# The softmax division of the banded and memory heads, moved from the probabilities to the gate

## The edit

In groups A and C VectorE no longer multiplies the probabilities: they are turned as they come from the exponential. The reciprocal sums stay one column for each unit of 128 queries. Four slots' columns are spread over the 64 channels of a head by TensorE: each column, broadcast to 64, is the stationary operand, and the 128 by 128 identity is the moving one, so that one bank of PSUM of 128 by 512 holds for every channel the reciprocals of the queries. That is 8 matmuls for a half phase. VectorE multiplies this bank into the gate, in a new operation, and then, as before, the values' bank into the gate. The bank used for it is the fourth score buffer, so A and C have three score buffers instead of four, like B. Group B keeps its way.

```diff
--- before.py
+++ after.py
@@ -1109,7 +1109,7 @@
     NG = len(PLANS[0])
     EARLY = 13 if kind == "B" else 1
     COPIES = {"B": 4, "A": 4, "C": 0}[kind]
-    NS = 3 if kind == "B" else 4
+    NS = 3
 
     TAIL = 18 if kind == "B" else 4
     kinds_v = {"A": ["v1"], "B": ["v16", "v4", "v1"], "C": ["v1"]}[kind]
@@ -1157,11 +1157,13 @@
     y_stored = [sem("y_stored0"), buf.last_stored if kind == "C" else sem("y_stored1")]
     mask_loaded = sem("mask_loaded") if prev else None
     scores_ready, max_ready, sums_ready = sem("scores_ready"), sem("max_ready"), sem("sums_ready")
-    weighted, turned, turned_copied = sem("weighted"), sem("turned"), sem("turned_copied")
+    weighted = sem("weighted") if kind == "B" else None
+    turned, turned_copied = sem("turned"), sem("turned_copied")
     values_done = sem("values_done")
     bank_read = sem("bank_read")
     coef_ready = sem("coef_ready")
-    step, exps_ready = sem("step"), sem("exps_ready")
+    widened, gate_scaled = (sem("widened"), sem("gate_scaled")) if kind != "B" else (None, None)
+    step, exps_ready = (sem("step"), sem("exps_ready")) if kind != "C" else (None, None)
     if kind == "B":
         kept, y_ready, shifted = sem("kept"), sem("y_ready"), sem("shifted")
         spread, gathered, spread_back, gathered_back = sem("spread"), sem("gathered"), sem("spread_back"), sem("gathered_back")
@@ -1338,17 +1340,14 @@
             if kind == "B" and slot == 12:
                 ge(pe, natural_copied, 4 * number(phase))
             if prev and isinstance(h, int) and h + s == 0 and slot < NS:
-                if slot < prev.NS:
-                    pe.wait_ge(prev.max_ready, prev.TOTAL - prev.NS + 1 + slot)
-                if slot == 3 and prev.kind == "B":
-                    pe.wait_ge(prev.coef_ready, prev.phases)
+                pe.wait_ge(prev.max_ready, prev.TOTAL - prev.NS + 1 + slot)
             ge(pe, max_ready, n - NS + 1)
             keys_hi, keys_lo = later_keys if kind == "A" and h >= 3 else (k_hi, k_lo)
             if kind == "C":
                 keys_hi, keys_lo = (k[:, h * NMEM:(h + 1) * NMEM] for k in (k_hi, k_lo))
             for j in range(2):
                 u = FLAT[s][2 * slot + j]
-                out = ps_s[:, slot % NS, j, 2 * P - u.keys:]
+                out = ps_s[:, n % NS, j, 2 * P - u.keys:]
                 w = queries_of(q, u, {"B": None, "A": s, "C": number(phase) % 3}[kind])
                 nc.tensor.matmul(out, w, keys_of(keys_hi, u), start=True, stop=False)
                 last = nc.tensor.matmul(out, w, keys_of(keys_lo, u), start=False, stop=True)
@@ -1414,7 +1413,7 @@
         def turn(phase, e):
             h, s = phase
             p = number(phase)
-            pe.wait_ge(weighted, p * NP + e + 1)
+            pe.wait_ge(weighted if kind == "B" else sums_ready, p * NP + e + 1)
             if prev and isinstance(p, int) and p == 0 and e < 2:
                 pe.wait_ge(prev.turned_copied, prev.TOTAL + e - 1)
             ge(pe, turned_copied, p * NP + e - 1)
@@ -1424,13 +1423,32 @@
                     last = nc.tensor.transpose(ps_t[:, e % 2, j, at * P:(at + 1) * P],
                                                probs[:, s, 2 * e + j, at * P:(at + 1) * P], ident[:])
             last.then_inc(turned, 1)
-        return named(scores=scores, exchange=exchange, turn=turn, times_values=times_values)
+
+        def widen(phase, e):
+
+            if kind == "B" or e % 4 != 1:
+                return
+            p, s, c = number(phase), phase[1], e // 4
+            n = p * NC + c
+            pe.wait_ge(coef_ready, p + 1 + (kind == "A"))
+            if n:
+                pe.wait_ge(gate_scaled, n)
+            elif prev.kind == "B":
+                pe.wait_ge(prev.coef_ready, prev.phases)
+            else:
+                pe.wait_ge(prev.gate_scaled, prev.phases * NC)
+            for i in range(4):
+                for j in range(2):
+                    u = FLAT[s][2 * (4 * c + i) + j]
+                    last = nc.tensor.matmul(place_of(ps_x[j * HD:(j + 1) * HD, :], u), coef[:, s, u.column:u.column + 1].broadcast_to([P, HD]),
+                                            ident[:], start=i == 0, stop=i == 3, skip_group_check=True)
+            last.then_inc(widened, 1)
+        return named(scores=scores, exchange=exchange, turn=turn, widen=widen, times_values=times_values)
 
     def vector_parts(dve):
         if kind == "A":
             nc.vector.tensor_scalar(sink[:, 1, :], sink[:, 0, :], -1.0, None, ALU.mult).then_inc(coef_ready, 1)
             dve.wait_ge(coef_ready, 1)
-        C1 = 1 if kind == "A" else 0
 
         def scores(phase, slot):
             h, s = phase
@@ -1453,7 +1471,7 @@
                 a = 2 * P - u.keys
                 start = sink_now[:, s, 1:2] if kind == "A" else 3e38
                 last = nc.vector.tensor_tensor_reduce(
-                    out=probs[:, s, 2 * slot + j, a:], in0=ps_s[:, slot % NS, j, a:], in1=masks[u.kind][:, a:],
+                    out=probs[:, s, 2 * slot + j, a:], in0=ps_s[:, n % NS, j, a:], in1=masks[u.kind][:, a:],
                     scale=-SCALE, scalar=start, op0=ALU.add, op1=ALU.min,
                     accum_out=stat[:, s, 0, u.column:u.column + 1])
             last.then_inc(max_ready, 1)
@@ -1534,10 +1552,12 @@
                                      mybir.AxisListType.X).then_inc(coef_ready, 1)
 
         def scale(phase, e):
+            if kind != "B":
+                return
             h, s = phase
             p = number(phase)
             if e == 0:
-                dve.wait_ge(coef_ready, p + 1 + C1)
+                dve.wait_ge(coef_ready, p + 1)
             for j in range(2):
                 u = FLAT[s][2 * e + j]
                 place = probs[:, s, 2 * e + j, 2 * P - u.keys:]
@@ -1577,25 +1597,38 @@
                     far[of * HD:(of + 1) * HD, :, :, g * HD + 32 * c:g * HD + 32 * c + 32], ALU.add)
             return last
 
+        def views(bank, s, c):
+
+            if kind == "C":
+                return bank, gate[:, s, c * CHUNK:(c + 1) * CHUNK]
+            by = gate[:, s, :].rearrange("p (r a) -> p r a", a=HD)[:, :, 32 * c:32 * c + 32]
+            return bank.rearrange("p (u r a) -> p u r a", u=4, a=32), by.rearrange("p (u r) a -> p u r a", u=4)
+
+        def scale_gate(phase, e):
+
+            if kind == "B" or e % 4 != 2:
+                return
+            h, s = phase
+            n = number(phase) * NC + e // 4
+            dve.wait_ge(widened, n + 1)
+            dve.wait_ge(gate_loaded[s], 32 * h + 32)
+            of, by = views(ps_x, s, e // 4)
+            nc.vector.tensor_tensor(by, of, by, ALU.mult).then_inc(gate_scaled, 1)
+
         def finish_bank(phase, d, c):
 
             h, s = phase
             p = number(phase)
             n = p * NC + c
             dve.wait_ge(values_done, p * NP + d + 1)
-            dve.wait_ge(gate_loaded[s], 32 * h + 32)
-            bank = ps_o[:, (MERGED + c) % 2, :]
-            if kind == "C":
-                by = gate[:, s, c * CHUNK:(c + 1) * CHUNK]
-            else:
-                by = gate[:, s, :].rearrange("p (r a) -> p r a", a=HD)[:, :, 32 * c:32 * c + 32]
-                bank = bank.rearrange("p (u r a) -> p u r a", u=4, a=32)
-                by = by.rearrange("p (u r) a -> p u r a", u=4)
             if kind == "B":
+                dve.wait_ge(gate_loaded[s], 32 * h + 32)
                 dve.wait_ge(kept, p * MERGED + MERGED)
                 ge(dve, y_ready, n)
                 add_far(c, 0)
             else:
+                dve.wait_ge(gate_scaled, n + 1)
+                bank, by = views(ps_o[:, (MERGED + c) % 2, :], s, c)
                 nc.vector.tensor_tensor(by, bank, by, ALU.mult).then_inc(bank_read, 1)
 
         def gated(phase, d):
@@ -1607,7 +1640,7 @@
             dve.wait_ge(bank_read, number(phase) * NC + c + 1)
             by = gate[:, s, :].rearrange("p (u r a) -> p u r a", u=4, a=HD)[:, :, :, 32 * c:32 * c + 32]
             nc.vector.tensor_tensor(by, summed.rearrange("p u (r a) -> p u r a", a=32), by, ALU.mult).then_inc(y_ready, 1)
-        return named(scores=scores, exchange=exchange if kind == "B" else inverse, scale=scale, finish=finish, finish_rest=finish_rest, gated=gated, copy_queries=copy_queries)
+        return named(scores=scores, exchange=exchange if kind == "B" else inverse, scale=scale, scale_gate=scale_gate, finish=finish, finish_rest=finish_rest, gated=gated, copy_queries=copy_queries)
 
     def scalar_parts(act):
 
@@ -1676,7 +1709,7 @@
 
     return named(
         kind=kind, heads=heads, phases=2 * heads, NP=NP, NS=NS, TAIL=TAIL, EARLY=EARLY, TOTAL=TOTAL,
-        scores_ready=scores_ready, values_done=values_done, max_ready=max_ready, turned=turned,
+        gate_scaled=gate_scaled, scores_ready=scores_ready, values_done=values_done, max_ready=max_ready, turned=turned,
         turned_copied=turned_copied, bank_read=bank_read, coef_ready=coef_ready, done_sem=done_sem, y_stored=y_stored,
```

(4 more changed lines are left out.)

## The program it belongs to

```python
def banded_attention(q, k, v, max_dist, sink):
    ...
    s = jnp.where(mask[:, None, None], s, -jnp.inf)
    m = jnp.max(s, axis=-1)
    if sink is not None:
        sink_b = sink.astype(jnp.float32)[None, None, :, :, None]
        m = jnp.maximum(m, sink_b)
    p = jnp.exp(s - m[..., None])
    denom = jnp.sum(p, axis=-1)
    if sink is not None:
        denom = denom + jnp.exp(sink_b - m)
    o = jnp.einsum('nbhgqk,nbkhd->nbqhgd', p, vw.astype(jnp.float32))
    o = o / jnp.moveaxis(denom, -1, 2)[..., None]
    ...

def reference(x, mem, pre_norm, w_in, sink_a, mem_norm, w_mem_kv, w_out, post_norm):
        ...
        proj = jnp.einsum('bsd,de->bse', u, w_in[l])
        qa, ka, va, ga, qb, kb, vb, gb, qc, gc = jnp.split(proj, IN_SPLITS, axis=-1)
        ...
        oa, _ = banded_attention(qa * scale, ka, va, A_WINDOW - 1, sink)
        ...
        # group B: three dilations, combined by their softmax denominators
        ...
        sc = jnp.einsum('bshd,bmhd->bhsm', qc * scale, mk,
                        preferred_element_type=jnp.float32)
        pc = jax.nn.softmax(sc, axis=-1)
        oc = jnp.einsum('bhsm,bmhd->bshd', pc, mv.astype(jnp.float32))
        ...
        y = jnp.concatenate([oa * jax.nn.silu(ga), ob * jax.nn.silu(gb),
                             oc * jax.nn.silu(gc)], axis=-1)
        y = jnp.einsum('bse,ed->bsd', y, w_out[l])
        h = h + rms_norm(y, post_norm[l])
```

## The kernel as it stood

| | us |
|---|---|
| median of 3 runs | 2164.6 |
| lowest, highest | 2164.4, 2168.8 |
| the profiled execution, from its first to its last instruction | 2163.3 |
| PE busy | 2054.7 (95%) |
| DVE busy | 1557.3 (72%) |
| ACT busy | 1351.1 (62%) |
| mean granted TensorE clock | 0.973 |

### Profiler output for the unedited kernel

How to read it: one execution, slowest core, us unless ns; L and a number is a source line. 1 busy time by engine, 2 the same in 40 slices (tenths; PEclk the granted TensorE clock), 3 DMA queues, 4 the chain that set the end, 5 groups by cost and what they waited for, 6 DMA issues and landing times. The chain is left out here.

```text
span 2163.3 us, 39340 instructions
## 1 busy us (share of the span) xinstructions
PE 2054.7 (95%) x12892; PEld 1717.7 (79%) x12892; DVE 1557.3 (72%) x4410; ACT 1351.1 (62%) x3520; POOL 114.9 (5%) x116
## 2 busy tenths in 40 slices
PE   5999899999999999999899999999899998999998
PEld 4787678888888888888777887888778887788886
DVE  6564674546664574446588989989799997888887
ACT  6454454544555464343699979989689998533333
POOL 1232310000000000002000000000000000000000
PEclk7999999999999999999799989989999999999999
DMA  4477576777577657589778676686869996245543
GB/s 157 144 243 217 170 240 179 221 242 218 154 225 223 219 182 244 199 276 273 179 147 157 133 142 135 131 166 121 166 149 214 232 270 179 98 158 175 174 158 113
DMA packets 351737, 401.40 MB, mean 186 GB/s; under 512 B 105617, under 2 KB 255249, under 8 KB 346689
## 3 DMA queue, kind: packets, MB, share of 16 engines
q1 hardware_dynamic: 343120, 364.80, 61.5%
q0 software_dynamic: 8432, 34.30, 5.1%
HBM read 255.62 MB, written 143.39 MB: 184 GB/s over the span
## 5 line engine op out<-in xcount | busy, mean ns | idle before, releaser
L854 PE MATMUL p_ps<-p_u_hi,p_w_hi 128*128 128x512 f32 x1344 | 534.7, 398 | 25.8 <-DVE p_p_c L739 10.6
L856 PE MATMUL p_ps<-p_u_hi,p_w_lo 128*128 128x512 f32 x1344 | 526.8, 392 | 0.0
L855 PE MATMUL p_ps<-p_u_lo,p_w_hi 128*128 128x512 f32 x1344 | 526.2, 392 | 0.0
L570 DVE TENSOR_TENSOR p_w_lo<-p_w_raw,p_w_hi 128x512 fp32r<-128x512 f32 x336 | 245.7, 732 | 331.4 <-ACT p_w_hi L423 329.8
L1621 ACT ACTIVATE probs<-probs,a_stat 128x256 f32<-128x256 f32 (+1 forms) x896 | 433.7, 489 | 49.2 <-DVE a_stat L1455 45.8
L423 ACT ACTIVATE p_w_hi<-p_w_raw 128x512 fp32r<-128x512 f32 x336 | 210.7, 628 | 331.7 <-PE p_ps L856 303.7
L854 PEld LDWEIGHTS p_ps<-p_u_hi,p_w_hi 128*128 128x128 f32 x1344 | 254.1, 189 | 86.1 <-DVE p_u_lo L577 12.0
L856 PEld LDWEIGHTS p_ps<-p_u_hi,p_w_lo 128*128 128x128 f32 x1344 | 254.0, 189 | 54.5
L1455 DVE CUSTOM_DVE_ANT_0 probs<-a_ps_s,fixed 128x256 f32<-128x256 f32 (+1 forms) x704 | 251.6, 396 | 63.2 <-PE a_ps_s L1354 61.9
L855 PEld LDWEIGHTS p_ps<-p_u_lo,p_w_hi 128*128 128x128 f32 x1344 | 254.4, 189 | 50.7
L1408 PE MATMUL a_ps_o<-a_pT,a_v 128*64 128x128 f32 x3320 | 256.7, 285 | 22.8 <-ACT a_pT L1645 21.5
(11 more groups left out here) (202 smaller groups left out, 2756.5 us busy)
## 6 DMA issues: line engine op xcount, KB each, us to landing
p_w_raw<-in_w_in SPq DMA_DIRECT2D x156, 256.0 KB, 3.6
p_w_raw<-scratch_w_s SPq DMA_DIRECT2D x144, 256.0 KB, 3.7
scratch_qk_hi<-p_out_a SPq DMA_DIRECT2D x80, 256.0 KB, 4.1
scratch_qk_lo<-p_out_b SPq DMA_DIRECT2D x80, 256.0 KB, 4.2
a_v<-scratch_v SPq DMA_DIRECT2D x40, 512.0 KB, 7.6
scratch_gate<-p_out_a SPq DMA_DIRECT2D x64, 256.0 KB, 3.9
scratch_v<-p_out_a SPq DMA_DIRECT2D x256, 64.0 KB, 2.3
a_gate<-scratch_gate SPq DMA_DIRECT2D x64, 256.0 KB, 5.9
```

Of the source, the lines that this page charges most:

```text
L570: nc.vector.tensor_tensor(w_lo[:, m % 3, :, :], w_raw[:, entry(j, g), :, :], w_hi[:, m % 3, :, :].bitcast(F32), ALU.subtract).then_inc(w_l ...
L854: nc.tensor.matmul(bank, hi, u_hi[j][:, k, :], start=j < 2 and k == 0, stop=False, skip_group_check=True)
L855: nc.tensor.matmul(bank, hi, u_lo[j][:, k, :], start=False, stop=False, skip_group_check=True)
L856: last = nc.tensor.matmul(bank, lo, u_hi[j][:, k, :], start=False, stop=k == KH - 1, skip_group_check=True)
```

## On the chip

New time over old: 1.010, so slower.

| | before | after |
|---|---|---|
| median | 2164.5 us (4 runs) | 2186.1 us (4 runs) |
| lowest, highest | 2160.9, 2168.8 | 2183.7, 2189.7 |
| span of the profiled execution | 2163.3 us | 2186.3 us |
| DVE busy | 1557.3 us | 1500.5 us |

The changed kernel is slower: ratio 1.010, 95% interval 1.0083 to 1.0118, or 21.6 us between the medians. VectorE has 57 us less work, and nothing of that reaches the end.

A forecast was written before the change was run, and what follows sets the result against it. With VectorE relieved, ScalarE and TensorE were to bound A, and TensorE C: A -2 us, C +9 us, sum +7 us, less 1 to 2 us for phases turning sooner, giving 2170 us, between 2154 and 2180.

The forecast's parts named there:

- The price of the matmuls: TensorE in groups A and C: 8 added matmuls for every four slots cost 0.85 us, so 0.21 us a slot.
- The further pause of 0.17 us: TensorE, with the added matmuls: perhaps another pause of 0.17 us on top of their 0.21 us a slot.
- The step that failed first: Group A: ScalarE limits at 1.61 us a slot, TensorE 1.45 then 1.66; 1.70 to 1.68 over 96 slots, -2 us.
- The step that failed next: Group C: pauses of 0.3 to 0.4 us in TensorE's 3.05 us round; 1.52 to about 1.66, 64 slots, +9 us.
- The small term: Phases no longer wait for all sums before they turn: 1 to 2 us less.
- three engines near their limit: In A VectorE busy 174.0 and ScalarE 170.3 of 180 us; in C VectorE 69.2, ScalarE 71.1, TensorE 74.7 of 75.
- strongest case for a faster kernel: TensorE's pauses absorb the new matmuls; A at 1.61, C at 1.43 us a slot: 14 us saved, 2151 us; faster: 0.27.
- What it rightly put at nothing: Groups A and C: fewer score buffers and the earlier need for the gate cost nothing.

## Afterwards

### Why the prediction was wrong

The prediction was 2170 us, with 2154 to 2180 as its range; the kernel took 2186.1. It had the direction, and the loss at a quarter of its size. Its mechanism, more work for a TensorE that has no slack, it had for C; for A it expected ScalarE to stay the limit, and there the mechanism was wrong.

**The main cause.** The change moves work from VectorE to TensorE. TensorE set the pace in C already, and in A it had less slack than was put on it. It adds 8 matmuls for every four slots of groups A and C; a slot is two units of 128 queries, and A has 96 slots, C 64. With only these matmuls added and VectorE's multiplications left in, the kernel takes 2183.6 us (ratio 1.0076, 1.0057 to 1.0094); with 2 of the 8 left and all else as changed it takes 2166.0. Per slot A goes from 1.73 to 1.81 us and C from 1.52 to 1.74; that is 96 x 0.08 + 64 x 0.22 = 22 us, and 21.6 were measured.

**The price of the matmuls was right.** The prediction read it off the product with the values, where the 16 weight loads of 8 matmuls take 0.85 us, so 0.21 us a slot. The timeline of TensorE in the kernel after has a round of two slots with the matmuls and one without (start, duration; a row with x16 is 8 matmuls of two records):

```profile
1650.11 0.40 PE L1352 MATMUL a_ps_s<-later_k_hi,q 128*128 128x256 f32 x1
...
1652.25 1.09 PE L1407 MATMUL a_ps_o<-a_pT,a_v 128*64 128x128 f32 x16
1653.17 1.04 PE L1443 MATMUL a_ps_s<-fixed,a_coef 128*64 128x128 f32 x16
1654.14 0.39 PE L1352 MATMUL a_ps_s<-later_k_hi,q 128*128 128x256 f32 x1
...
1654.78 0.60 PE L1423 MATMUL a_ps_t<-fixed,probs 128*128 128x128 f32 x4
...
1656.28 1.09 PE L1407 MATMUL a_ps_o<-a_pT,a_v 128*64 128x128 f32 x16
1657.31 0.39 PE L1352 MATMUL a_ps_s<-later_k_hi,q 128*128 128x256 f32 x1
```

With them the round takes 1654.14 - 1650.11 = 4.03 us, without them 3.17: 0.86 us for 8 matmuls. The further pause of 0.17 us that the prediction allowed for did not come, since they follow the values' product at once.

The Trainium skill says in its page TensorE: Matmul & The Clock Gate, section LDWEIGHTS, that a weight load takes P / 1.2 ns, where P is its number of columns. By that rule, the spacing in the trace agrees: with a mean record of 0.273 us, the records of the new matmuls, with 64 columns, start (1.04 - 0.273) / 15 = 51 ns apart (53 by the rule), and those of the transposes, with 128 columns, (0.60 - 0.273) / 3 = 109 ns apart (107 by the rule). The length of one weight load's own record does not follow it: 137 ns in the mean with 64 columns, 140 in the transposes with 128.

**The step that failed first: TensorE's own time in A.** The prediction took 1.45 us a slot by estimate and let it grow to 1.66, still under the 1.70 at which it saw A run, so A was to gain 2 us. But TensorE's undisturbed round of two slots, one that holds no pause longer than 0.17 us, is 3.15 us. That stood in the timeline of the kernel before too:

```profile
1650.69 0.40 PE L1353 MATMUL a_ps_s<-later_k_hi,q 128*128 128x256 f32 x1
...
1653.84 0.39 PE L1353 MATMUL a_ps_s<-later_k_hi,q 128*128 128x256 f32 x1
...
1656.99 0.39 PE L1353 MATMUL a_ps_s<-later_k_hi,q 128*128 128x256 f32 x1
```

That is 1.58 us a slot, and 0.215 more make 1.79; 1.81 was measured. So TensorE and not ScalarE became A's limit. A alone ran at 1.73 us a slot; the 1.70 came from a stretch that held 31 us of C. A's slack was some 0.15 us a slot, less than what was put on it. How the 1.45 was worked out isn't said; a round without its two pauses of 0.17 us is 2.81 us, or 1.41 a slot, so the pauses were probably left out. This step cost some 7 to 10 of the 16 us by which the forecast missed: A was to get 2 us faster, and took 8 us longer by its pace per slot, or 5 from the start of its first phase to that of its last (180.4 for 175.5).

**The step that failed next: pauses taken for slack.** For C the prediction saw 0.3 to 0.4 us of pauses in a round of 3.05 us and let them absorb part of the new work, 1.52 to 1.66 us a slot. They absorbed none: 1.74, or 14 us in C where 9 were forecast. With the multiplications taken out of the kernel before, so that VectorE was busy 35.8 of 65 us in C, the pauses stayed and C kept its 1.51 us a slot. These rows of TensorE's weight loads in that kernel mark two rounds, 3.04 and 3.05 us long, with the pause ahead in brackets:

```profile
1777.48 0.19 PEld L1353 LDWEIGHTS a_ps_s<-a_v,q 128*128 128x128 f32 x1 [0.17 <-issue]
...
1779.50 0.85 PEld L1408 LDWEIGHTS a_ps_o<-a_pT,a_v 128*64 128x64 f32 x16 [0.17 <-issue]
1780.52 0.19 PEld L1353 LDWEIGHTS a_ps_s<-a_v,q 128*128 128x128 f32 x1 [0.17 <-DVE a_stat L1455]
...
1783.57 0.19 PEld L1353 LDWEIGHTS a_ps_s<-a_v,q 128*128 128x128 f32 x1 [0.17 <-issue]
```

The pause is 0.17 us whether its row names another engine or none ("issue"), and the relief of VectorE doesn't take it away, so it is no slack. What makes it was not tested.

**The small term.** The prediction took off 1 to 2 us where phases no longer wait for all sums before they turn. No such gain shows: from A's last sink copy to C's first scores the changed kernel took 12.8 us, against 11.4 before, and from C's last scores to the last product with the values 17.2 us, against 14.8.

**What VectorE's relief was worth.** The prediction called VectorE one of three engines near their limit, and its time mattered in A only. The relief alone, with the probabilities left undivided, gave 6 us (ratio 0.9969, 0.9951 to 0.9987), all in A, where the pace stops at 1.62 us a slot with ScalarE busy 119.6 of 120 us. The prediction's strongest case for a faster kernel, 14 us by both groups running at ScalarE's pace, needed C at 1.43 us a slot; without those multiplications C ran at 1.51.

**What it rightly put at nothing.** Three score buffers instead of four: with these alone the kernel before took 2164.9 us against 2165.4. The gate is needed two slots earlier: with the new multiplication put two slots later the changed kernel took 2182.5 us against 2186.1, and the intervals of their ratios (1.0058 to 1.0124 and 1.0083 to 1.0118) overlap.

**What stays open.** Part of the 6.6 us by which the kernel with 2 of 8 matmuls (2166.0 us) is slower than the one without VectorE's multiplications (2159.3). The 2 matmuls cost 0.86 / 16 = 0.05 us a slot, so some 3 us in C, and about 1 in A, where TensorE's 1.58 and 0.05 come out just above ScalarE's 1.62. The other 2 to 3 us, C at 1.59 us a slot and A at 1.65, are only in part the wait for the gate: with its multiplication put two slots later C ran at 1.57, but A at 1.70. A cheaper way to spread the sums was not tried.

### What to carry to other kernels

Before moving work between engines, find each engine's undisturbed round: the spacing of the same instruction from one round to the next where nobody holds it up. Work moved onto an engine whose round already equals the pace is paid in full: in C 0.21 us a slot were added, and the pace grew by 0.22. Work taken off the others is worth only the distance to the next such round: here 6 us for 77 us less of VectorE's busy time (1557.3 and 1480.3 us). Where three engines are all over 90% busy, test the relief alone first: here its 6 us were the most that the change could have gained, had the matmuls been free.

### What the runs showed of the hardware

- TensorE's weight loads pause for 0.17 us twice in a round of two slots: ahead of the product with the values and ahead of the scores that follow it. Between scores and transposes, and between the values' product and the new matmuls, there is no pause. The two pauses stay when the other engines have slack: the round in C is 3.04 to 3.05 us both in the kernel before, with VectorE busy 94% of the time, and without its multiplications, with VectorE busy 55%.
- A matmul in fp32 with 64 stationary and 128 moving columns leaves two records and costs 0.86 / 8 = 0.108 us in a stream. The stationary operand of the new matmuls was one column broadcast 64 times, and a weight load of it has a mean record of 137 ns, against 136 for the plain one of the values' product.
